# Entry to the second block: squares and scaling of y's halves in turns on ScalarE and VectorE, a fused update of x, and a first projection that begins with four k-tiles

## The diff under test

For each half of y, multiplication by the gain (`gain_y`) and the rest of the update are now separate: `update_x` multiplies the gained half by the reciprocal root and adds it to x in one instruction. In the first tile ScalarE squares half 0 while VectorE gains half 1, and then the other way round. ScalarE's list puts the squares of the first tile's x ahead of the fourth square of y and of `token_root(5)`; `PARTS` and `MEANS` give the new order of the partial sums and means. TensorE starts the first projection after the first copied half (k-tiles 0 to 3) and waits for the second ahead of k-tile 4.

```diff
--- before.py
+++ after.py
@@ -138,6 +138,8 @@
 MOD_STEP = {0: 0, 1: 1, 2: 2, 3: 3, 6: 4, 7: 5, 8: 6, 9: 7}
 PAIRS = 16
 FOX_STEPS = 8
+PARTS = list(range(11)) + [12, 13, 11] + list(range(14, 24))
+MEANS = [0, 1, 2, 3, 4, 6, 5, 7, 8, 9, 10, 11]
 
 
 def two_blocks(nc, A, out):
@@ -438,6 +440,7 @@
         yb_c = sem("yb_copied")
         moe_dve = sem("moe_dve_step")
         moe_done = sem("moe_done")
+        y_scaled = sem("second_half_of_y_scaled")
 
         landed2 = [sem(f"slot_landed_b{i}") for i in range(RING)]
         bank_done2 = sem("bank_done_b")
@@ -735,12 +738,14 @@
                 n_part[0] += 1
                 if n >= 2:
                     act.wait_ge(part_sq, n - 1)
-                nc.scalar.activation([spare, spare_in, spare_mid, spare_final][0 if n < 8 else 1 if n < 16 else n // 4 - 2][n % 2], src, ACT.Square, scale=D ** -0.5, accum_out=part_ms[:, n:n + 1])\
+                scratch = [spare, spare_in, spare_mid, spare_final][0 if n < 8 else 1 if n < 16 else n // 4 - 2][n % 2]
+                nc.scalar.activation(scratch, src, ACT.Square, scale=D ** -0.5,
+                                     accum_out=part_ms[:, PARTS[n]:PARTS[n] + 1])\
                   .then_inc(part_sq, 1)
 
             def token_root(n):
 
-                act.wait_ge(mean_ready, n + 1)
+                act.wait_ge(mean_ready, MEANS.index(n) + 1)
                 nc.scalar.activation(tok_r[:, n:n + 1], mean_ms[:, n:n + 1], ACT.Sqrt, bias=C("eps"))\
                   .then_inc(tok_root, 1)
 
@@ -810,17 +815,25 @@
                                      [PT, AO, AS[0], AS[1]][c][:, :].rearrange("p (a b) -> p a b", b=P), ACT.Copy)\
                   .then_inc(hT_ready, 1)
 
-            for tt in range(TT):
-                act.wait_ge(moe_done, tt + 1)
-                for h in range(2):
-                    square_half(PB[2 * tt + h][:, :])
-                token_root(4 + tt)
-            for tt in range(TT):
-                square_of_x(4 + 2 * tt)
-                square_of_x(5 + 2 * tt)
-                token_root(6 + tt)
-                copy_normed(2 * tt, 0)
-                copy_normed(2 * tt + 1, 0)
+            act.wait_ge(moe_done, 1)
+            square_half(PB[0][:, :])
+            act.wait_ge(y_scaled, 1)
+            square_half(PB[1][:, :])
+            token_root(4)
+            act.wait_ge(moe_done, 2)
+            square_half(PB[2][:, :])
+            square_of_x(4)
+            square_of_x(5)
+            token_root(6)
+            square_half(PB[3][:, :])
+            token_root(5)
+            copy_normed(0, 0)
+            copy_normed(1, 0)
+            square_of_x(6)
+            square_of_x(7)
+            token_root(7)
+            copy_normed(2, 0)
+            copy_normed(3, 0)
             act.dma_start(gain_ffn, A["gain_rows"][1, :].partition_broadcast(P)).then_inc(gain_ffn_in, 16)
 
 
@@ -1131,13 +1144,13 @@
 
             def token_mean(n):
 
-                dve.wait_ge(part_sq, 2 * n + 2)
+                dve.wait_ge(part_sq, 1 + max(PARTS.index(2 * n), PARTS.index(2 * n + 1)))
                 V.tensor_tensor(mean_ms[:, n:n + 1], part_ms[:, 2 * n:2 * n + 1], part_ms[:, 2 * n + 1:2 * n + 2],
                                 ALU.add).then_inc(mean_ready, 1)
 
             def token_rstd(n):
 
-                dve.wait_ge(tok_root, n + 1)
+                dve.wait_ge(tok_root, MEANS.index(n) + 1)
                 step(V.reciprocal(tok_r[:, n:n + 1], tok_r[:, n:n + 1]))
 
             def scale_y(tt, n, gain, h):
@@ -1306,22 +1319,37 @@
 
             dve.wait_ge(gain2_in, 16)
             dve.wait_ge(gain_mix_in, 16)
+            def gain_y(tt, h):
+
+                return V.tensor_tensor(scaled_ffn[:, h, :], PB[2 * tt + h][:, :], gain2[:, half_of(h)], ALU.mult)
+
+            def update_x(tt, h):
+
+                V.scalar_tensor_tensor(out=xtok[:, tt, half_of(h)], in0=scaled_ffn[:, h, :],
+                                       scalar=tok_r[:, 4 + tt:5 + tt], in1=xtok[:, tt, half_of(h)],
+                                       op0=ALU.mult, op1=ALU.add).then_inc(x_half, 1)
+
+            dve.wait_ge(moe_done, 1)
+            gain_y(0, 1).then_inc(y_scaled, 1)
+            dve.wait_ge(part_sq, 9)
+            step(gain_y(0, 0))
             token_mean(4)
             token_rstd(4)
-            step(scale_y(0, 4, gain2, 0))
-            token_mean(5)
-            add_y(0, 0)
-            step(scale_y(0, 4, gain2, 1))
-            add_y(0, 1)
-            token_rstd(5)
-            step(scale_y(1, 5, gain2, 0))
+            update_x(0, 0)
+            update_x(0, 1)
+            dve.wait_ge(x_half, 6)
+            dve.wait_ge(part_sq, 11)
+            gain_y(1, 0)
             token_mean(6)
-            step(scale_y(1, 5, gain2, 1))
             token_rstd(6)
             for h in range(2):
                 norm_half(hn1, 0, h, 6, gain_mix)
-            for h in range(2):
-                add_y(1, h)
+            dve.wait_ge(part_sq, 14)
+            step(gain_y(1, 1))
+            token_mean(5)
+            token_rstd(5)
+            update_x(1, 0)
+            update_x(1, 1)
             token_mean(7)
             token_rstd(7)
             for h in range(2):
@@ -1533,12 +1561,12 @@
                                  start=k == 0, stop=k == K - 1)
                 ins.then_inc(state[1], 1)
 
-            def tokens(W, src, tt, n=512, inside=None):
+            def tokens(W, src, tt, n=512, inside={}):
 
                 pb = bank()
                 for k in range(KD):
-                    if inside is not None and k == 6:
-                        inside()
+                    if k in inside:
+                        inside[k]()
                     ins = mm(pb[:, 0:n], src[:, k, tt * P:tt * P + P], W[:, k, 0:n], start=k == 0, stop=k == KD - 1)
                 ins.then_inc(state[1], 1)
 
@@ -1904,9 +1932,10 @@
             state[:] = [BANKS2, bank_done2, act_evac2, dve_evac2, landed2]
             turn_normed(hn1, 0, 0)
             turn_normed(hn1, 1, 0)
-            pe.wait_ge(hT_ready, 2)
+            pe.wait_ge(hT_ready, 1)
             need(0)
-            tokens(slot(0, KD, 512), hT, 0, inside=lambda: [turn_normed(hn1, c, 0) for c in (2, 3)])
+            tokens(slot(0, KD, 512), hT, 0, inside={4: lambda: pe.wait_ge(hT_ready, 2),
+                                                    6: lambda: [turn_normed(hn1, c, 0) for c in (2, 3)]})
             pe.wait_ge(hT_ready, 4)
             pe.wait_ge(small2_in, 16)
             for kk in range(2):
@@ -2061,7 +2090,7 @@
             tokens(slot(12, KD, 512), merged2, 0)
             tokens(slot(13, KD, 512), merged2, 0)
             tokens(slot(12, KD, 512), merged2, 1)
-            tokens(slot(13, KD, 512), merged2, 1, inside=lambda: [turn_normed(hn2, c, 4) for c in (0, 1)])
+            tokens(slot(13, KD, 512), merged2, 1, inside={6: lambda: [turn_normed(hn2, c, 4) for c in (0, 1)]})
             turn_normed(hn2, 2, 4)
             turn_normed(hn2, 3, 4)
             pe.wait_ge(hT_ready, 8)
```

## What the kernel has to compute

```python
# end of block one (f: output of the experts)
x = x + gt2 * rmsnorm(f[:B * S].reshape(B, S, D), g_post_ffn[i])

# entry to block two
def rmsnorm_2(x, g):
    xf = x.astype(jnp.float32)
    y = xf * lax.rsqrt(jnp.mean(xf * xf, axis=-1, keepdims=True) + EPS)
    return (y * g.astype(jnp.float32)).astype(x.dtype)

h = rmsnorm_2(x, norm_mix_g)
gq, gk, gv, gr, glr, fq, fk, fv, ff, g_gla, g_fox = jnp.split(h @ w_in, IN_OFFSETS, axis=-1)
```

## The kernel as it stood

| | us |
|---|---|
| median of 3 runs | 1789.67 |
| lowest, highest | 1788.26, 1793.27 |
| profiled execution: its own time | 1789.63 |
| profiled execution: span of the trace | 1787.7 |
| TensorE busy | 1687.4 (94%) |
| VectorE busy | 464.2 (26%) |
| ScalarE busy | 241.0 (13%) |

### One profiled run, no edit

One profiled execution on the slowest core, in us unless ns is written; L12 is line 12 of the kernel. 1 busy time (PEld: TensorE's weight loads), 2 busy tenths in 40 slices (PEclk: granted clock), 3 DMA queues, 4 the chain that ended last, 5 costly groups with the idle time before them and its releaser, 6 DMA issues.

```text
span 1787.7 us, 19424 instructions
## 1 busy us (share of the span) xinstructions
PE 1687.4 (94%) x7788; PEld 841.0 (47%) x7788; DVE 464.2 (26%) x1027; ACT 241.0 (13%) x491; POOL 9.1 (1%) x5
## 2 busy tenths in 40 slices
PE   4999999899999999999999999999989999999998
PEld 2766677433333323233333333232345687588853
DVE  2303442321221212121222212121231623144411
ACT  2013440100000000000000000000131321100100
POOL 0010000000000000000000000000000000000000
PEclk9999999899999999999999999999989999999999
DMA  9652845579999999999999999999973231434400
GB/s 394 262 118 102 348 175 205 202 319 423 429 428 429 429 428 428 429 429 429 428 429 428 429 429 429 428 429 429 428 312 141 95 141 66 182 142 153 171 30 24
DMA packets 48705, 542.79 MB, mean 304 GB/s; under 512 B 13876, under 2 KB 14004, under 8 KB 15768
## 3 DMA queue, kind: packets, MB, share of 16 engines
q1 hardware_dynamic: 37584, 534.79, 72.1%
q10 hardware_dynamic: 11080, 7.42, 1.6%
HBM read 541.13 MB, written 1.06 MB: 303 GB/s over the span
## 4 chain that ended last, share of the span: by engine, by line
PE 61%; DMA 35%; DVE 2%; ACT 1%; issue 1%; SPq 0%; ACTq 0%; DVEq 0%
DMA ring<-experts_dram 34%; PE scores L1829 12%; PE proj L1542 9%; PE proj L2075 9%; PE proj L1532 6%; PE proj L2087 4%; PE att_out L1866 4%; PE proj L1659 3%; PE proj L1708 3%; PE turned L1797 1%; PE proj L1578 1%; PE scores L1624 1%; PE att_out L1648 1%; DMA rows<-rows_dram 1%; PE proj L1675 1%
## 5 line engine op out<-in xcount | busy, mean ns | idle before, releaser
L1829 PE MATMUL scores<-ring,arena 128*64 128x512 f32 x2112 | 475.3, 594 | 33.2 <-DMA ring<-experts_dram 29.1
L1829 PEld LDWEIGHTS scores<-ring,arena 128*64 128x64 f32 x2112 | 147.4, 137 | 347.8 <-issue 263.2
L1866 PE MATMUL att_out<-ring,arena 128*64 128x512 f32 x1024 | 233.9, 598 | 0.0
L1542 PE MATMUL proj<-ring,arena 128*128 128x512 f32 x384 | 169.8, 600 | 3.1 <-DVE arena L1112 2.5
L2075 PE MATMUL proj<-arena,ring 128*128 128x256 f32 x704 | 155.2, 384 | 0.7 <-ACT arena L809 0.7
L1281 DVE COPY arena<-turned 128x512 f32<-128x512 f32 x33 | 22.8, 691 | 493.9 <-PE turned L1797 493.9
L2075 PEld LDWEIGHTS proj<-arena,ring 128*128 128x128 f32 x704 | 135.7, 193 | 19.9 <-ACT arena L809 0.9
L1866 PEld LDWEIGHTS att_out<-ring,arena 128*64 128x64 f32 x1024 | 68.0, 136 | 140.9 <-issue 140.9
L1542 PEld LDWEIGHTS proj<-ring,arena 128*128 128x128 f32 x384 | 72.9, 192 | 91.9 <-issue 87.8
L1532 PE MATMUL proj<-arena,ring 128*128 128x256 f32 x512 | 113.1, 381 | 0.0
L1532 PEld LDWEIGHTS proj<-arena,ring 128*128 128x128 f32 x512 | 96.5, 190 | 14.9 <-issue 1.8
(11 more groups left out here) (311 smaller groups left out, 1124.2 us busy)
## 6 DMA issues: line engine op xcount, KB each, us to landing
ring<-experts_dram SPq DMA_DIRECT2D x196, 2048.0 KB, 22.9
ring<-stream_dram SPq DMA_DIRECT2D x54, 2048.0 KB, 8.2
arena<-experts_dram SPq DMA_DIRECT2D x2, 2048.0 KB, 9.9
ring<-stream_dram SPq DMA_DIRECT2D x2, 1024.0 KB, 17.9
arena<-rpb_dram ACTq DMA_DIRECT2D x16, 128.0 KB, 4.1
arena<-gain_rows_dram ACTq DMA_DIRECT2D x3, 512.0 KB, 5.2
arena<-xT_dram SPq DMA_DIRECT2D x1, 1024.0 KB, 7.4
arena<-ctxT_dram SPq DMA_DIRECT2D x1, 1024.0 KB, 9.7
```

Source lines behind the costliest of these rows:

```text
L1542: ins = mm(pb[:, 0:n], src[:, k, tt * P:tt * P + P], W[:, k, 0:n], start=k == 0, stop=k == KD - 1)
L1829: ins = mm(AS[n][parts, :], xe[:, k % 4, k // 4, :], W[:, kk, n * D + feats.start:n * D + feats.stop], start=False, stop=k == KD - 1, skip ...
L1866: ins = mm(AO[parts, :], act_s[:, kk, s - 4, :], W[:, kk, feats], start=s == 4 and kk == 0, stop=s == 5 and kk == 3)
```

## A guess before measuring

The prediction took a chain between engines, not any engine's throughput, as the bound. The projection starts 1.9 us sooner, worth 2.0 or 1.1 us depending on the clock; sum 1.8 us off, giving 1787.9 us, range 1785.8 to 1790.0.

## Measured

| | before | after |
|---|---|---|
| median, us | 1791.37 (20 runs) | 1786.59 (20 runs) |
| lowest, highest, us | 1787.81, 1794.58 | 1784.90, 1790.96 |
| profiled execution: its own time, us | 1789.63 | 1785.35 |
| profiled execution: span of the trace, us | 1787.7 | 1783.5 |

The account below looks back on a forecast made before the run.

Parts of the forecast that it names:

- The end is set by the chain: From TensorE's last combine to the first projection, waits between engines set the end; what the projection's start gains should reach it.
- x's first tile is complete 1.5 us sooner: First tile's update: gains multiplied during the squares, two fused updates of 0.75 us left, x complete near 1306.5.
- The norm also loses 0.3 us of waiting: Norm of the first tile: no wait behind VectorE's second-tile scaling, start near 1308.2, first transposes near 1309.0 instead of 1310.72.
- The early start gives 0.6 us more: First projection at k-tile 0: 0.6 us, partly lost behind the second tile's root; start near 1311.5 instead of 1313.38.
- Full clock returns as long after the transposes as before: TensorE's clock in the projection: rise 7.2 us after the transposes keeps 2.0 us; rise at the same moment leaves 1.1.
- The strongest way to a slower end: Hole before the projection or late copy delays the clock's rise by several microseconds: 1791.5 us; slower by over 0.3%, chance 0.03.

## Looking back

### Why the prediction was right, and which of its terms were off

The prediction was 1787.9 us, 1.8 us less than before, within 0.3%. Measured were 1786.59 us and a ratio of 0.9984 (2.9 us less, 1.6 to 4.1): the forecast sum lies inside that interval, near its lower end. **The main cause of the outcome is the shorter chain of waits between TensorE's last combine and its first projection**, 11.86 us before and 9.50 us after, and nothing of it is given back later: from the next stage to the end the spans are 454.93 and 454.97 us. The time alone is weak support, as the stated range, 1785.8 to 1790.0 us, also holds the 1789.67 us of the kernel before. In the traces the stage became 2.70 us shorter where 1.8 was forecast; of the 0.9 us between them 0.24 lies ahead of the first transpose, 0.24 between it and the projection, and 0.4 in the clock.

- *The end is set by the chain, and what it gains reaches the end.* Right, by those numbers.
- *With the gains multiplied under the squares and two fused updates left, x's first tile is complete 1.5 us sooner.* Right: it was put 5.0 us after the combine, and the trace has the updates' end at 4.92 (1303.49 + 1.42 - 1299.99). The forecast start of the updates, 3.5 us after the combine, was also met (3.50). With the update alone put back to four steps, the transposes began 1.22 us later.
- *The norm also loses 0.3 us of waiting behind work on the second tile, so the transposes begin 1.7 us sooner.* The mechanism was right and its size small: 1.96 us. The norm follows the mean of x after 0.73 us (1305.69 to 1306.42) where it took 1.05 (1308.87 to 1309.92), which is the forecast 0.3. From the second square of x to the mean the changed kernel takes 0.75 us (1304.94 to 1305.69), where 0.86 was carried over from the kernel before (1308.01 to 1308.87), in which VectorE was still busy with the second tile. With the update undone the new order by itself gave 0.74 us.
- *The early start gives 0.6 us more, but the copy stands behind the second tile's root, so that the projection starts 1.9 us sooner.* The mechanism was right and the size small: 2.36 us. By itself, in the kernel before, the early start gave 0.85 us and not 0.6. The root does stand in the way, and what it costs was about right: the forecast leaves 0.16 of the 0.6 us (1.88 at the projection less 1.72 at the transposes), so it takes 0.44, and 0.47 was measured. The copy was put 9.3 us after the combine and came at 8.87. With TensorE made to wait for both copied halves again the projection began 0.48 us later; with the copies ahead of the root, 0.47 us sooner. At the projection's start the parts add up: 0.74 (order) + 1.22 (fused update) + 0.85 (early start) - 0.45 (held by the root) = 2.36 us. The 0.45 is what closes the sum, close to the 0.47 measured by itself; the fused update without the new order was not run.
- *Full clock returns as long after the transposes as before (7.2 us, 2.0 us are gained) or at the same moment (1.1 us is gained).* This step failed: it did neither. Its sums were a little high as well, since a projection that starts 1.9 us sooner gains 1.8 us in the first case and, with 1.9 us more at half clock, about 0.95 in the second. In the changed kernel the rise came 6.1 us after the first transpose, and the projection's k-tiles took 9.83 us instead of 10.17, 0.34 us to the good. The forecast had no ground for that gain, and it need not be the change's: with the same transposes and only the early start undone the rise came 8.5 us after them and the k-tiles took 10.80 us. In the six traces whose clock fell here they took 9.58 to 10.80 us, a spread of 1.2 us that one trace does not foretell. On the two levels, the Trainium skill, TensorE: Matmul & The Clock Gate, "What's actually happening", says "the default state is throttled, and activity releases the throttle", and that the number of slow matmuls at a start varies from run to run. The traces agree with the first: with 56 idle transposes added in the gap of the kernel before, the clock never fell there and the first 12 instructions of the projection took 5.42 us instead of 7.65. The second fits their spread, but no kernel has two traces here.
- *The strongest way to a slower end is a rise of the clock that comes several microseconds later, 1791.5 us.* It was not seen: the latest rise, 8.5 us after the first transpose instead of 7.2, left the k-tiles 0.63 us longer than before, less than the start had gained.

A part of the gain depends on that clock. With TensorE kept busy in both kernels the projections began 11.21 and 9.50 us after the combine, only 1.71 us apart instead of 2.36: the kernel before then has its transposes done sooner, while the changed one still waits for the second tile's root. Keeping TensorE busy in the kernel before gave as much (ratio 0.9981, 0.9971 to 0.9991) as the change did.

The 4.2 us between the profiled spans and the 4.8 us between the medians overstate the change. Of the 4.2, 1.53 us arose ahead of the last combine. In one profiled run from the upper group of times (1790.87 us, the changed kernel with its update in four steps again) an extra stretch at half clock near 366 to 373 us, in a stage that is the same in all these kernels, did 42 instructions in 12 us instead of 58, and the last combine came 3.5 us later than in the kernel before. That the upper group has more time at half clock is in its lower mean clock (0.989 in all eight such runs of the changed kernel, 0.990 or 0.991 in the other twelve). Whether it always lies in that stage is open, as only one run of the group was profiled.

### What to carry to other kernels

Where an engine idles behind a chain of short operations, count from the event that starts the chain, not from the start of the span: differences of 0.5 us are then plain in one trace (the first transpose came 7.23 or 7.24 us after the combine in four traces), while 10 to 20 timed runs could not tell them apart. Whatever does not need a reduction's result (here the gain) can be computed while the reduction runs and the rest fused into one operation; then look through each engine's list for work on the next tile that stands ahead of the last step of this one (here 0.47 us). A gap that dropped TensorE's clock cost twice here, once as idle time and again in what followed (1.6 to 2.9 us in the projection's k-tiles, which took 9.58 to 10.80 us where the clock had fallen and 7.94 at full clock), and the second part differed from trace to trace.

### What the runs showed of the hardware

- The clock fell 3.2 to 4.9 us after TensorE's last matmul and rose 5.1 to 8.5 us after its first transpose, in the six traces in which it fell here: the kernel before fell at 4.2 and rose at 7.2, the changed kernel at 4.5 and 6.1, the changed kernel without the early start at 3.5 and 8.5. In the last two TensorE had resumed at the same distance from the combine, to 0.01 us.
- The stretch at half clock lasted 6.8 us in three of these traces (changed kernel, update in four steps, copies ahead of the root) and 10.2 us in the other three (kernel before, early start undone, early start alone).
- Transposes of the identity with no reader held the clock at full through gaps of 7.2 and 5.2 us. Their own price was not seen: the transposes of x still began 9.21 and 7.23 us after the combine.
- The same eight k-tiles of the projection took 9.58 to 10.80 us in the six traces in which they began at half clock, and 7.94 us in both traces at full clock.
